# First two weight chunks of nine products loaded and split in the preceding block; layer 1 queries and keys in one block

### Which function is being tuned?

```python
h = modulate(rmsnorm(x, g_attn[i]), sh1, sc1)
y = h @ w_qkv                  # queries and keys: na_qk in layer 0; swa_q and swa_k in layer 1
x = x + gt1 * (attention(...) @ w_o)       # na_o, swa_o
h = modulate(rmsnorm(x, g_ffn[i]), sh2, sc2)
u = conv(h @ w_up) + conv_b                # ffn_up0, ffn_up1
x = x + gt2 * ((a * jax.nn.silu(g)) @ w_down)   # a, g = halves of u; ffn_down0, ffn_down1
```

### Which lines change?

A class `Ahead` holds the first two chunks of a product: their load, rounding and subtraction are issued by the block that precedes the product, into buffers of their own, and the product starts with chunk 2. Nine of the twelve calls of `product` use it: `w_out`, `w_query`, `na_qk`, `na_o`, `ffn_up0`, `swa_k`, `swa_o`, `ffn_up1` and `ffn_down1`. `w_projT`, `swa_q` and `ffn_down0` do not; there the second load waits until the first has landed, and the roundings of chunks 0 and 1 come after the activations' chunks 0 and 1. The place in the preceding block depends on it: after the pair of tiles n - 4 in an attention, behind the last split of a product or of `stage_values`, and before the last two squares in a product with `sums`. `swa_q` and `swa_k` share one block. Several buffers move to other addresses, and the layer-1 feed-forward buffers have the width of the latent tokens. The arithmetic is the same.

```diff
+class Ahead:
+
+
+    def __init__(self, k, w, k_chunks, raw_at, split_at, parts=1):
+        k.names += 1
+        self.k, self.nc, self.w, self.parts, self.kp, self.split_at = k, k.nc, w, parts, k_chunks // parts, split_at
+        size = self.kp * P
+        self.raw = [k.place(f"ahead_raw{k.names}_{r}", raw_at + r * size, self.kp, P) for r in range(2)]
+        self.high, self.low = ([k.place(f"ahead_{s}{k.names}_{r}", split_at + (2 * i + r) * size, self.kp, P, dtype=FR) for r in range(2)]
+                               for i, s in enumerate(("high", "low")))
+        self.loaded = [k.shared(f"ahead_in{r}") for r in range(2)]
+        self.rounded, self.ready = k.shared("ahead_high"), k.shared("ahead_low")
+        self.at = [s.base for s in self.loaded], self.rounded.base, self.ready.base
+        for s, n in [(s, 16) for s in self.loaded] + [(self.rounded, 2), (self.ready, 2)]:
+            s.base += n
+
+    def load(self, sp):
+        for r in range(2):
+            source = self.w[r // self.parts].rearrange("p (k n) -> p k n", n=P)[:, r % self.parts * self.kp:(r % self.parts + 1) * self.kp, :]
+            sp.dma_start(self.raw[r][:, :, :], source).then_inc(self.loaded[r].sem, 16)
+
+    def round(self, act):
+        for r in range(2):
+            act.wait_ge(self.loaded[r].sem, self.at[0][r] + 16)
+            self.nc.scalar.activation(self.high[r][:, :, :], self.raw[r][:, :, :], ACT.Copy).then_inc(self.rounded.sem, 1)
+
+    def subtract(self, pool):
+        for r in range(2):
+            pool.wait_ge(self.rounded.sem, self.at[1] + r + 1)
+            self.nc.gpsimd.tensor_tensor(self.low[r][:, :, :], self.raw[r][:, :, :], self.high[r][:, :, :].bitcast(F32), ALU.subtract
+                                         ).then_inc(self.ready.sem, 1)
+
+    def wait(self, pool):
+        pool.wait_ge(self.ready.sem, self.at[2] + 2)
+
+
 def product(k, block, w, n_chunks, k_chunks, pieces, high, low, at, epilogue, scalar=None, full=None, norm=None, parts=1,
-            split_at=None, side=None, sums=None):
+            split_at=None, side=None, sums=None, ahead=None, then=None):
...
-    w_high, w_low = ([k.place(f"w_{s}{k.names}_{r}", split_at + (2 * i + r) * kp * P, kp, P, dtype=FR) for r in range(2)]
-                     for i, s in enumerate(("high", "low")))
+    done = 0 if ahead is None else 2
+    assert ahead is None or (ahead.split_at == split_at and ahead.kp == kp)
+    w_high, w_low = (ahead.high, ahead.low) if ahead else (
+        [k.place(f"w_{s}{k.names}_{r}", split_at + (2 * i + r) * kp * P, kp, P, dtype=FR) for r in range(2)] for i, s in enumerate(("high", "low")))
...
-        for r in range(RING):
+        if ahead:
+            sp.wait_ge(k.w_low.sem, k.w_low.at(0))
+        for r in range(done):
+            sp.sem_inc(k.weights_in[r % n_raw].sem, 16)
+        for r in range(done, RING):
             load(0, r)
+            if r == 0:
+                sp.wait_ge(k.weights_in[0].sem, k.weights_in[0].at(16))
         if side:
             for r in range(RING):
                 side.load(sp, 0, r)
...
+        if then:
+            then.load(sp)
...
+        if ahead:
+            act.wait_ge(k.w_low.sem, k.w_low.at(0))
+            act.sem_inc(k.w_high.sem, done)
         if norm:
             norm.squares(act)
             norm.factor(act)
-            round_weights(0, 0)
-            round_weights(0, 1)
+            for r in range(done, 2):
+                round_weights(0, r)
             if norm.loads:
                 norm.loads.context(act)
             norm.scalar(act)
         elif full is not None:
             for c in range(k_chunks):
-                if c == 4:
-                    round_weights(0, 0)
-                    round_weights(0, 1)
                 nc.scalar.activation(high[:, c, 0:width], full[:, c, 0:width], ACT.Copy).then_inc(k.x_high.sem, 1)
+                if c < 2 and c >= done:
+                    round_weights(0, c)
         else:
-            round_weights(0, 0)
-            round_weights(0, 1)
+            for r in range(done, 2):
+                round_weights(0, r)
         if side:
             side.scalar(act)
...
                         sums.square(act, c)
+                        if then and c == n_chunks - 3:
+                            then.round(act)
...
+        if then:
+            then.round(act)
...
+        if ahead:
+            ahead.wait(pool)
+            pool.wait_ge(k.product_done.sem, k.product_done.at(0))
+        pool.sem_inc(k.w_low.sem, n_raw + done)
         if sums:
             for it in range(passes):
                 for r in range(RING):
-                    weights_low(it, r)
+                    if it * RING + r >= done:
+                        weights_low(it, r)
                     c = it * per + r // parts - 2
                     if r % parts == parts - 1 and c > 0:
                         sums.add(pool, c)
+            if then:
+                then.subtract(pool)
             sums.add(pool, n_chunks - 2)
             return
-        with pool.Fori(0, passes) as it:
-            for r in range(RING):
-                weights_low(it, r)
+        for r in range(done, RING):
+            weights_low(0, r)
+        if passes > 1:
+            with pool.Fori(0, passes - 1) as before:
+                it = before + 1
+                for r in range(RING):
+                    weights_low(it, r)
+        if then:
+            then.subtract(pool)
...
     @block.vector
     def _(dve):
+        if ahead:
+            dve.wait_ge(k.bank_read.sem, k.bank_read.at(0))
         dve.sem_inc(k.bank_read.sem, per * n_pieces)
...
-def stage_attention(k, name, pairs, scores_at, turned_at, stat_at, sink=None, table=None):
+def stage_attention(k, name, pairs, scores_at, turned_at, stat_at, sink=None, table=None, then=None, then_after=0):
...
     with nc.Block() as block:
+        @block.sync
+        def _(sp):
+            if then_after:
+                sp.wait_ge(reduced.sem, reduced.at(2 * then_after))
+            then.load(sp)
+
         @block.gpsimd
         def _(pool):
             for w, pair in enumerate(pairs):
@@ -1174,6 +1247,8 @@
                 nc.gpsimd.tensor_scalar(p, p, den(w, 1), None, ALU.mult).then_inc(normed_upper.sem, 1)
                 if table:
                     table.beside(pool, w)
+                if w == n - 4:
+                    then.subtract(pool)
...
@@ -1294,6 +1369,8 @@
                     store(w - 2)
                 if w + 2 < n:
                     exp(w + 2)
+                if w == n - 4:
+                    then.round(act)
...
-    stage_attention(k, "dil", pairs, [37000 + i * TOK for i in range(6)], 37000 + 6 * TOK, PICKS_AT)
+    ahead = Ahead(k, t["w_out"], KD, 48000, W_OUT_SPLIT)
+    stage_attention(k, "dil", pairs, [37000 + i * TOK for i in range(6)], 37000 + 6 * TOK, PICKS_AT, then=ahead)
+    return ahead
...
+    query_ahead = Ahead(k, t["w_query"], KD, 43008, FREE + RING * D)
...
-        product(k, block, t["w_out"], KD, KD, LATENT, high, low, BIG + 2 * KD * SEQ, add_to_x(k, lambda c, i: 1.0, LATENT), full=f.mixT, sums=Squares(k, LATENT))
-    return f
+        product(k, block, t["w_out"], KD, KD, LATENT, high, low, BIG + 2 * KD * SEQ, add_to_x(k, lambda c, i: 1.0, LATENT), full=f.mixT, sums=Squares(k, LATENT),
+                split_at=W_OUT_SPLIT, ahead=ahead, then=query_ahead)
+    return query_ahead
...
-    sums = Squares(k, LATENT, at + KD * CTX, KD - 1, 3)
+    sums = Squares(k, LATENT, at, KD - 2, 3)
...
+            then.load(sp)
...
+            then.round(act)
...
+            then.subtract(pool)
...
+    ahead = Ahead(k, t["na_o"], KD, FREE + RING * D, NA_O_SPLIT)
...
-    stage_attention(k, "na", pairs, [H_HIGH + i * TOK for i in range(4)] + [behind, behind + TOK], H_HIGH + 4 * TOK, PICKS_AT, table=table)
+    stage_attention(k, "na", pairs, [H_HIGH + i * TOK for i in range(4)] + [behind, behind + TOK], H_HIGH + 4 * TOK, PICKS_AT, table=table,
+                    then=ahead, then_after=3 * ALL_TILES)
+    up_ahead = Ahead(k, t[f"ffn_up{layer}"], KD, H_LOW, FFN_SPLITS[layer])
...
-        product(k, block, t["na_o"], KD, KD, both, high, low, FREE, add_to_x(k, lambda c, i: mod_col(k, layer, 2, c, i), both), full=b.q, sums=Squares(k, both),
-                side=Modulation(k, t, ((4 * KD, 1, 2),), BIG + 2 * KD * TOK, BIG + 2 * KD * TOK + 2 * D, 43008))
+        product(k, block, t["na_o"], KD, KD, both, high, low, NA_O_AT, add_to_x(k, lambda c, i: mod_col(k, layer, 2, c, i), both), full=b.q, sums=Squares(k, both),
+                side=Modulation(k, t, ((4 * KD, 1, 2),), NA_O_AT + RING * D, NA_O_AT + RING * D + 2 * D, FREE - 2 * D),
+                split_at=NA_O_SPLIT, ahead=ahead, then=up_ahead)
+    return up_ahead
...
-        product(k, block, t["swa_q"], KD, KD, LATENT, k.h_high, k.h_low, FREE, copy_to(k, lambda it, r, i: one(b.q, it * RING + r, 0, SEQ), LATENT),
-                norm=modulated_norm(k, layer, "g_attn", 0, both),
```

(109 more changed lines are left out.)

### What did one profiled run look like?

How to read it: one execution, slowest core, us unless ns; L and a number is a source line. 1 busy time by engine, 2 the same in 40 slices (tenths; PEclk the granted TensorE clock), 3 DMA queues, 4 the chain that set the end, 5 groups by cost and what they waited for, 6 DMA issues and landing times. The chain is left out here.

```text
span 4146.2 us, 56249 instructions
## 1 busy us (share of the span) xinstructions
PE 3735.8 (90%) x19130; PEld 3025.3 (73%) x19130; DVE 2672.8 (64%) x5251; ACT 1395.9 (34%) x1939; POOL 1410.0 (34%) x606
## 2 busy tenths in 40 slices
PE   7857889999999989999999989889998977788989
PEld 5644677778888778888877756568887865566867
DVE  7554578888888689999988446575454062745440
ACT  2204223335555322232232147622222122453331
POOL 3002433433333344444443126432222320243433
PEclk9857999999999999999999989989999988899999
DMA  5101344434554665666644340211111130012222
GB/s 207 53 20 61 128 141 139 149 132 148 189 188 164 219 202 188 197 189 197 189 145 166 100 79 2 77 56 61 66 56 56 56 132 34 6 41 96 91 77 90
DMA packets 242889, 475.30 MB, mean 115 GB/s; under 512 B 47307, under 2 KB 127179, under 8 KB 237804
## 3 DMA queue, kind: packets, MB, share of 16 engines
q1 hardware_dynamic: 222300, 433.11, 31.9%
q10 hardware_dynamic: 20480, 40.80, 2.6%
HBM read 397.82 MB, written 71.83 MB: 113 GB/s over the span
## 5 line engine op out<-in xcount | busy, mean ns | idle before, releaser
L342 POOL TENSOR_TENSOR w_low<-w_raw,w_high 128x1024 fp32r<-128x1024 f32 (+1 forms) x204 | 546.6, 2682 | 1067.1 <-ACT w_high L294 1067.1
L229 PE MATMUL psum<-h_high,w_high 128*128 128x512 f32 (+1 forms) x1696 | 625.6, 369 | 103.7 <-DVE h_low L582 66.5
L230 PE MATMUL psum<-h_low,w_high 128*128 128x512 f32 (+1 forms) x1696 | 622.1, 367 | 0.0
L231 PE MATMUL psum<-h_high,w_low 128*128 128x512 f32 (+1 forms) x1696 | 615.6, 363 | 0.0
L294 ACT ACTIVATE w_high<-w_raw 128x1024 fp32r<-128x1024 f32 (+1 forms) x204 | 226.5, 1111 | 908.2 <-PE psum L231 854.6
L1516 POOL TENSOR_TENSOR pick_u_low<-pick_u_raw,pick_u_high 128x1024 fp32r<-128x1024 f32 x128 | 311.4, 2432 | 569.3 <-ACT pick_u_high L1570 569.3
L229 PEld LDWEIGHTS psum<-h_high,w_high 128*128 128x128 f32 x1696 | 324.6, 191 | 182.5 <-issue 88.8
L1771 POOL TENSOR_TENSOR v_low<-v_raw,v_high 128x1024 fp32r<-128x1024 f32 x128 | 308.1, 2408 | 409.6 <-ACT v_high L1757 409.6
L229 PE MATMUL psum<-h_high,pick_u_high 128*128 128x512 f32 x1024 | 412.5, 403 | 0.0
L229 PE MATMUL psum<-a_high,v_high 128*128 128x512 f32 x1024 | 399.5, 390 | 14.1 <-DVE v_context L1823 14.1
L230 PE MATMUL psum<-h_low,pick_u_high 128*128 128x512 f32 x1024 | 402.5, 393 | 0.0
(11 more groups left out here) (380 smaller groups left out, 7102.4 us busy)
## 6 DMA issues: line engine op xcount, KB each, us to landing
pick_u_raw<-in_expert_uT SPq DMA_DIRECT2D x128, 512.0 KB, 3.5
v_raw<-in_expert_v SPq DMA_DIRECT2D x128, 512.0 KB, 3.9
mod_w<-in_w_mod SPq DMA_DIRECT2D x88, 512.0 KB, 3.8
w_raw<-in_ffn_up SPq DMA_DIRECT2D x88, 512.0 KB, 3.4
gelu_dram<-pick_gelu ACTq DMA_DIRECT2D x128, 256.0 KB, 2.0
gates_dram<-gate_plane SPq DMA_DIRECT2D x32, 1024.0 KB, 7.2
g<-gates_dram SPq DMA_DIRECT2D x64, 512.0 KB, 5.1
p<-gelu_dram SPq DMA_DIRECT2D x128, 256.0 KB, 5.1
```

Source lines behind the costliest of these rows:

```text
L229: nc.tensor.matmul(bank, w_high, x_high, start=first, stop=False)
L230: nc.tensor.matmul(bank, w_high, x_low, start=False, stop=False)
L231: return nc.tensor.matmul(bank, w_low, x_high, start=False, stop=last)
L342: nc.gpsimd.tensor_tensor(w_low[r % 2][:, :, :], raw[r % n_raw][:, :, :], w_high[r % 2][:, :, :].bitcast(F32), ALU.subtract).then_inc(k.w_ ...
```

### How fast was the old version?

| What | Value |
|---|---|
| Time, median of 3 | 4,149.22 us |
| Profiled execution, its own time | 4,147.98 us |
| Span of the profile | 4,146.2 us |
| TensorE (PE) busy | 3,735.8 us, 90% |
| VectorE (DVE), ScalarE (ACT), GpSimd (POOL) busy | 64%, 34%, 34% |
| Mean granted TensorE clock | 0.939 of full speed |
| TensorE waits at the start of `w_out`, `na_o`, `swa_o`, `ffn_down1` for GpSimd's w_low | 8.2, 10.8, 8.1, 14.5 us |
| the same in `swa_k` (two waits) and in `ffn_down0` | 11.6 and 16.0 us |
| Longest TensorE wait at the start of `w_query`, `na_qk`, `ffn_up0`, `ffn_up1` for VectorE's h_low | 12.9, 14.8, 14.9, 11.7 us |
| Last SiLU of `ffn_up1` (L2057): start, duration | 4,003.59, 0.63 us |
| First matmul of `ffn_down1`: start | 4,015.08 us |
| GpSimd's subtraction of one chunk: 1,024 columns; 1,408 columns (`ffn_down`) | 2.4 to 2.8 us; 3.4 us |
| First matmuls after such a wait, then those that follow: from one to the next | 0.43 us, then 0.23 us |

### What happened to the run time?

About level: a run takes 0.25% less time than it did.

The kernel takes 4,138.93 us after the change (median of 13 runs, 4,136.63 to 4,141.2) and 4,149.22 us before (13 runs, 4,145.63 to 4,153.3). The ratio is 0.9975, with a 95% interval of 0.9967 to 0.9984: about 10 us faster, where 32 were forecast. The profiled execution spans 4,136.4 us, against 4,146.2.

What follows compares the result with a forecast made beforehand. TensorE was taken to bound the kernel (90% busy). 31 us from weight waits plus 14 from normalization waits, less 15 given back, made 30 us and a little more: 4,117 us, range 4,101 to 4,133.

Steps and rivals of the forecast that it cites:

- the gain at the nine starts: Starts of nine products: 31 us where TensorE waits for the weights' low part, 14 us where it waits for the normalization.
- The price in the attentions: Near the end of each of three attentions, new ScalarE and GpSimd work would cost 4 us, 12 in all.
- the expert stage: At the end of the expert stage, 3 us would be given back.
- Its named way to the other side: Subtractions stretch VectorE in every preceding block and stall attentions 15 us each; 45 to 50 us given back, near 4,152 us.
- Where the weights ended the wait: Starts of w_out, na_o, swa_k, swa_o, ffn_down1: two chunks ready end TensorE's wait for the weights' low part; 31 us won.
- the reading of the block's end: ffn_down1 wins only 1 to 2 of 14.5 us: roundings follow the last SiLU, two 3.4 us subtractions hold the end.
- Where the normalization ended the wait: Starts of w_query, na_qk, ffn_up0, ffn_up1: without GpSimd's subtractions stretching VectorE, 3 to 4 us less each, 14 us.
- the two kinds of start: Product starts where TensorE waits for the weights' low part (31 us) and where it waits for the normalization (14 us).
- ffn_down0 and swa_q: These two products were to stay within a microsecond or two.

### Why was the prediction wrong?

The forecast was 4,117 us, with 4,101 to 4,133 as its range; 4,138.93 was measured. The direction and the gain at the nine starts came out (42.7 us, 45 forecast). The price in the attentions was 23.5 us and not 12, because a wait was left out of it; three smaller losses of 9.5 us together were not in the sum, and 3 us set aside for the expert stage were not paid. That is 42.7 - 23.5 - 9.5 = 9.7 us in the two traces, where the sum had 30.

**The main cause.** The change gained some 43 us at the starts of nine products and gave back 23.5 us at the ends of the three attentions, because there GpSimd's program has the subtraction of the new weights ahead of a pair's normalization, while the rounding that it needs comes later, behind the exponentials of pair n - 2 in ScalarE's program. GpSimd stood idle for 5.5, 6.7 and 6.7 us, in the sliding-window attention the last 4.5 of them with the next normalization ready behind it, and TensorE waited 6.0, 6.8 and 7.1 us for that normalization. Moving only the rounding two pairs earlier took the kernel to 4,121.67 us, moving only the subtractions to the last two pairs to 4,120.74 us: 17 and 18 us less than the changed kernel, with the same work (the kernel before took 4,149.92 us beside these two and 4,149.22 us beside the changed kernel). In both all three waits are gone.

**The step that failed.** The prediction counted the work in the attentions (2.1 us on ScalarE, 5.5 on GpSimd), set the cost at 4 us for each attention, 12 in all, and put the wait of one piece for the other at nothing: it did not compare where the two pieces stand in their engines' programs. Measured were 7.1, 8.3 and 8.1 us, slow matmuls after the stop included. With the wait removed the same work cost 7.0 us in all with the subtractions moved and 12.4 with the rounding moved, so for the work alone 12 us was no bad figure; what was missing is the wait, 11 to 16.5 us. Its named way to the other side, VectorE stretched by GpSimd in the attentions, was not it: with the subtractions moved, GpSimd's work is the same and the stall is gone. A run with the work cut into two pieces bears this out: 4,147.65 us, as GpSimd stood idle for 5.5 to 8.2 us ahead of each of the six pieces of 2.35 us, and the attentions lost 32 us in all. The Trainium skill, in "PSUM — Partial Sum Buffer", section "Engine vs sequencer instructions", says that "ScalarE/VectorE/GpSimdE queues are strict FIFO"; the trace agrees, as GpSimd left a normalization alone that had been ready for 9 us.

**Where the weights ended the wait,** 31 us were forecast in five starts, 25.7 came: w_out 5.6 and swa_o 5.6 (6 each), na_o 7.6 (8), ffn_down1 1.3 (1 to 2). swa_k gave 5.6 and not 10: of the 11.6 us in two waits that the table of the kernel before gives to swa_k, 8.4 are at its start, and 3.2 lie inside swa_q, which does not use the new class. For ffn_down1 the reading of the block's end was right: the wait went from 14.5 to 13.1 us, since the roundings follow the last SiLU.

**Where the normalization ended the wait,** 14 us were forecast and 17.0 came. That the two kinds of start together came within 3 us of the forecast is partly luck, as one was 5 too little and the other 3 too much. VectorE's two instructions that ran beside GpSimd's subtractions in ffn_up0 went from 2.58 and 2.98 us to 0.56 and 0.96. The Trainium skill, "SBUF — State Buffer", section "Who interferes with whom", says that a VectorE instruction with two inputs in SBUF contends with a GpSimd instruction that reads SBUF, and that a `tensor_scalar` can do so in its two-port mode; these four durations agree. In the three other starts these two instructions had not been stretched before (0.56 and 0.96 us in na_qk); there the scaling or the split behind them ran beside the subtractions and got shorter by 4.2 us (na_qk), 4.1 (ffn_up1) and 2.2 (w_query). The other 3.2 us of w_query's 5.3 are a cause that the forecast did not name: ScalarE no longer rounds weights ahead of the activations, and VectorE no longer waits for that.

**The end of the expert stage** was to cost 3 us; no loss shows there: TensorE's lead was 3.7 us early in that stage and 4.1 at its end.

**ffn_down0 and swa_q** were to stay within a microsecond or two; they lost 2.9 and 3.1. In ffn_down0 the first weights landed no sooner for being loaded alone (rounded from 4.27 us after the block's start, 4.16 before, and 4.26 in the run with both loads at once again), while the second rounding, now after the activations' chunk 1, held their split back: ScalarE stood idle for 2.05 us until its load had landed. With the old order of loads and roundings TensorE lost nothing there, and the kernel took 4,136.0 us, though that is not clear of the changed kernel's time by the intervals. The loss in swa_q is not explained.

**Not in the sum at all:** the matmuls of ffn_down1 follow each other every 234 ns and not every 227 after their operands were moved, 3.5 us in all. The start address of the weights is not the cause, by the run that moved them by 32 bytes (233 ns, 4,139.15 us); the rest is open.

### What carries over to other kernels?

Work that is slipped into another pipeline has two costs: its length, and the time that an engine stands at its head because the input is not there yet. Before placing it, put the producer's and the consumer's programs side by side and place the consumer behind the point where the producer is done; what already flows through that consumer waits along. Splitting the work into smaller pieces made it worse here, as each piece still had to wait.

### What did the runs show of the hardware that was not expected?

GpSimd had room for the whole extra piece: with its input there, 4.68 us of subtraction between two pairs of the sliding-window attention held up no normalization, and GpSimd was idle for 0.52 us after it. A wait of 7.1 us of TensorE in that attention cost 8.1, as the granted clock was 0.50 (1.2 GHz) from 3,668 to 3,674 us. And the same 528 matmuls of 512 columns took 3% longer at the granted clock of 1.00 with their operands in other places (234 ns from one to the next, 227 before), and not because of the 32 bytes by which the weights were moved back (233 ns).
